# mLSTM state updates in one go ahead of the taps, and a start with halved weight chunks, two queues and two more banks

## The diff under test

VectorE adds all eight of a head's state updates right after the sample output, ahead of the taps; TensorE's order of the products stays. The first two weight chunks are loaded and split in two halves. The norm's gains and the first two of four pieces of x are asked for on ScalarE's queue, the other two on SyncE's. The first layer's fourth and fifth tile use banks 6 and 7, and the norm's matmuls move from the third tile into the fourth.

```diff
--- before.py
+++ after.py
@@ -54,6 +54,8 @@
 DECAY_DVE = (1, 4)
 WARM = 6
 PIECES_X = 4
+HALVED = 2
+HEAD_START = {3: 6, 4: 7}
 OWN_LAST = (5, 6, 7)
 SLOTS = 5
 SSLOTS = 11
@@ -151,7 +153,10 @@
 
     def tile(t):
         phase = TILES[t][0]
-        use(t, (t - START[phase]) % (3 if phase in ("even", "odd") else 4))
+        if t in HEAD_START:
+            use(t, HEAD_START[t])
+        else:
+            use(t, (t - START[phase]) % (3 if phase in ("even", "odd") else 4))
 
     def out_tail(phase):
         for t in range(START[phase] + 4, START[phase] + KD):
@@ -188,7 +193,7 @@
             front("a", 0, "five")
             job("abc2", "act", "five")
         tile(t)
-        if t == T0 + 2:
+        if t == T0 + 3:
             job("norm0", "act", "five")
         if t - 1 in VALUE:
             job(f"v{VALUE.index(t - 1)}", "dve", "five")
@@ -525,6 +530,9 @@
         const_in, table_in, vec_in, gain_in = sem("const_in"), sem("table_in"), sem("vec_in"), sem("gain_in")
         sst_in, fst_in = sem("sst_in"), sem("fst_in")
         raw_in = [sem(f"raw_in{i}") for i in range(RING)]
+        half_in = [sem(f"half_in{i}") for i in range(HALVED)]
+        half_hi, half_lo = sem("half_hi"), sem("half_lo")
+        HALF = [slice(i * CHUNK * P // 2, (i + 1) * CHUNK * P // 2) for i in range(2)]
         st_in = [sem(f"st_in{i}") for i in range(SLOTS)]
         st_out = [sem(f"st_out{i}") for i in range(SLOTS)]
         sts_in = [sem(f"sts_in{i}") for i in range(SSLOTS)]
@@ -671,7 +679,11 @@
                     c = at[0]
                     if c >= RING:
                         sp.wait_ge(lo_ready, c - RING + 1)
-                    sp.dma_start(raw[:, c % RING, :], wts[c]).then_inc(raw_in[c % RING], 16)
+                    if c < HALVED:
+                        sp.dma_start(raw[:, c, HALF[0]], wts[c][:, HALF[0]]).then_inc(half_in[c], 16)
+                        sp.dma_start(raw[:, c, HALF[1]], wts[c][:, HALF[1]]).then_inc(raw_in[c], 16)
+                    else:
+                        sp.dma_start(raw[:, c % RING, :], wts[c]).then_inc(raw_in[c % RING], 16)
                     at[0] += 1
 
             def load(n):
@@ -736,8 +748,7 @@
                 sp.dma_start(sts[n % SSLOTS], h_in[b][:, g * GW:(g + 1) * GW]).then_inc(sts_in[n % SSLOTS], 16)
 
             stream(1)
-            sp.dma_start(vec[:, 0:KD], vecs[:, 0:KD]).then_inc(gain_in, 16)
-            for i in range(PIECES_X):
+            for i in range(PIECES_X // 2, PIECES_X):
                 piece = slice(i * KD // PIECES_X, (i + 1) * KD // PIECES_X)
                 sp.dma_start(xT[:, piece, :], xin[:, piece, :]).then_inc(x_in[i], 16)
             stream(2)
@@ -815,7 +826,9 @@
                     for t in ts:
                         out = mb(t)[:, 0:T]
                         c, pos = place(t, k)
-                        if k == k0 or pos == 0:
+                        if c < HALVED and k < CHUNK // 2:
+                            pe.wait_ge(half_lo, c + 1)
+                        elif k == k0 or pos == 0 or c < HALVED:
                             pe.wait_ge(lo_ready, c + 1)
                         xh, xl = rhs(k)
                         h = wh[:, c % RING, pos * P:(pos + 1) * P]
@@ -991,11 +1004,12 @@
                 mm(banks[0][:, 0:T], rstd[:, 0:P], rstd[:], start=True, stop=True)
             tiles([T0], operand_of(0), (xlo_ready, 0))
             tiles([T0 + 1], operand_of(0))
-            tiles([T0 + 2], operand_of(0), None, 0, 3)
+            tiles([T0 + 2], operand_of(0))
+            tiles([T0 + 3], operand_of(0), None, 0, 3)
             pe.wait_ge(const_in, 16)
             norm(0)
-            tiles([T0 + 2], operand_of(0), None, 3, KD)
-            for t in range(T0 + 3, T0 + BODY):
+            tiles([T0 + 3], operand_of(0), None, 3, KD)
+            for t in range(T0 + 4, T0 + BODY):
                 if t == COLS:
                     gate_columns()
                 if t == FRONT:
@@ -1412,14 +1426,27 @@
                 wait_tile_empty(eng, OG[i])
                 s.do(act(hF[:, i, :], hF[:, i, :], ACT.Sigmoid))
 
+            def split_half(c, half):
+
+                eng.wait_ge(half_in[c] if half == 0 else raw_in[c], 16)
+                s.do(act(wh[:, c, HALF[half]], raw[:, c, HALF[half]], ACT.Copy), hi_ready if half else half_hi)
+                at[0] += half
+
+            eng.dma_start(vec[:, 0:KD], vecs[:, 0:KD]).then_inc(gain_in, 16)
+            for i in range(PIECES_X // 2):
+                piece = slice(i * KD // PIECES_X, (i + 1) * KD // PIECES_X)
+                eng.dma_start(xT[:, piece, :], xin[:, piece, :]).then_inc(x_in[i], 16)
             log_and_exp()
-            split(0)
+            split_half(0, 0)
             eng.wait_ge(gain_in, 16)
             for i in range(KD):
                 if i % (KD // PIECES_X) == 0:
                     eng.wait_ge(x_in[i // (KD // PIECES_X)], 16)
                 s.do(act(hH[:, i, :], xT[:, i, :], ACT.Copy, scale=v("norm0", i)), xhi_ready)
-            split(1)
+                if i == 1:
+                    split_half(0, 1)
+            split_half(1, 0)
+            split_half(1, 1)
             for i in range(KD):
                 s.do(act(hF[:, i, :], xT[:, i, :], ACT.Square), sq_ready)
                 if i == 3:
@@ -1904,10 +1931,21 @@
                     scaled_rows(t, i, pad[:, i % 4, :], W1)
 
             do(nc.vector.memset(rstd[:], 0.0), blank)
-            split(0)
+            def split_half(c, half):
+
+                eng.wait_ge(hi_ready if half else half_hi, c + 1)
+                do(tt(wl[:, c, HALF[half]], raw[:, c, HALF[half]], wh[:, c, HALF[half]].bitcast(F32), ALU.subtract),
+                   lo_ready if half else half_lo)
+                at[0] += half
+
+            split_half(0, 0)
             eng.wait_ge(gain_in, 16)
             for i in range(KD):
                 low(0, i)
+                if i == 1:
+                    split_half(0, 1)
+            split_half(1, 0)
+            split_half(1, 1)
             split(2)
             for i in range(KD // 2 + 1, KD):
                 eng.wait_ge(sq_ready, i + 1)
@@ -1969,8 +2007,6 @@
                 if h == 0:
                     front("a", 0, 0)
                     value_a(7)
-                else:
-                    updates_a(h - 1, range(4, NB))
                 step_a(t + 1)
                 if h > 1:
                     back("a", h - 2)
@@ -1983,11 +2019,10 @@
                     normalise("a", h - 1, h - 1)
                 step_a(t + 3, taps=False)
                 sample_out_a(h)
-                updates_a(h, range(4))
+                updates_a(h, range(NB))
                 if h + 1 < AH:
                     taps_of(t + 1)
             step_a(T0 + FILL)
-            updates_a(AH - 1, range(4, NB))
             taps_of(T0 + FILL - 3)
 
             def masked_scores(g):
```

## What the kernel has to compute

```python
h = rmsnorm(x, norm_mix_g[layer])
p = h @ w_in                     # q, k, v, gates, og | z, xbc, dt
# per mLSTM head (4 heads, dk 128, dv 256) and sample:
num = einsum(s, v) + einsum(q, C) * w_prev
C_new = C * decay + einsum('bshd,bshv->bhdv', k * g, v)   # the state update
ya = head_norm(h, g) * sigmoid(og)
xbc = silu(causal_dwconv(xbc, conv0, conv_w, conv_b))     # width 4: the taps
...
out = concatenate([ya, yb]) @ w_out
```

## The kernel as it stood

| what | before |
|---|---|
| median of the runs | 1013.66 us |
| the profiled execution: its time, its span | 1012.27 us, 1010.5 us |
| TensorE busy (matmul) | 979.3 us, 97% |
| VectorE busy | 752.2 us, 74% |
| ScalarE busy | 568.3 us, 56% |
| GpSimd busy | 380.8 us, 38% |
| mean granted TensorE clock | 0.987 |
| the 16 DMA engines, mean rate | 175 GB/s |

### Profiler output for the unedited kernel

How to read it: one execution, slowest core, us unless ns; L and a number is a source line. 1 busy time by engine, 2 the same in 40 slices (tenths; PEclk the granted TensorE clock), 3 DMA queues, 4 the chain that set the end, 5 groups by cost and what they waited for, 6 DMA issues and landing times.

```text
span 1010.5 us, 19184 instructions
## 1 busy us (share of the span) xinstructions
PE 979.3 (97%) x7240; PEld 931.1 (92%) x7240; DVE 752.2 (74%) x1338; ACT 568.3 (56%) x960; POOL 380.8 (38%) x597
## 2 busy tenths in 40 slices
PE   8999999989999999999999999999999999999996
PEld 7998887766799999999999989998989999999995
DVE  6886898986767999984458757777665799998543
ACT  6637676854456666664443465666545666555531
POOL 3112241441115777760016512222311477777101
PEclk9999999999899999999999999999999999999998
DMA  8563554526464554445547637666644454444541
GB/s 306 190 235 125 177 174 158 201 105 196 148 215 167 168 167 167 164 147 195 167 138 232 227 132 219 209 199 206 209 143 168 159 169 167 163 162 164 193 136 47
DMA packets 65260, 177.22 MB, mean 175 GB/s; under 512 B 6080, under 2 KB 24512, under 8 KB 65168
## 3 DMA queue, kind: packets, MB, share of 16 engines
q1 hardware_dynamic: 64880, 174.86, 52.1%
q0 software_dynamic: 288, 1.12, 0.3%
HBM read 154.92 MB, written 21.05 MB: 174 GB/s over the span
## 4 chain that ended last, share of the span: by engine, by line
PE 85%; DVE 8%; ACT 3%; issue 2%; DMA 2%; SPq 1%; DVEq 0%; ACTq 0%
PE bank L823 25%; PE bank L825 24%; PE bank L824 24%; DVE wl L1660 2%; DMA raw<-wts 2%; PE bank L879 1%; ACT wh L1254 1%; PE bank L1192 1%; PE bank L1160 1%; DVE E L2063 1%; PE bank L1122 1%; DVE cy L1787 1%; DVE st L1950 1%; PE bank L891 1%; PE bank L1166 0%
## 5 line engine op out<-in xcount | busy, mean ns | idle before, releaser
L1254 ACT ACTIVATE wh<-raw 128x1024 fp32r<-128x1024 f32 x257 | 270.7, 1057 | 297.0 <-PE bank L825 286.0
L1660 DVE TENSOR_TENSOR wl<-raw,wh 128x1024 fp32r<-128x1024 f32 x257 | 316.0, 1233 | 158.7 <-ACT wh L1254 156.8
L823 PE MATMUL bank<-hH,wh 128*128 128x288 f32 x1160 | 350.4, 302 | 3.9 <-DVE wl L1660 2.1
L824 PE MATMUL bank<-hL,wh 128*128 128x288 f32 x1160 | 342.4, 295 | 0.0
L825 PE MATMUL bank<-hH,wl 128*128 128x288 f32 x1160 | 341.5, 294 | 0.0
L823 PEld LDWEIGHTS bank<-hH,wh 128*128 128x128 f32 x1160 | 218.1, 188 | 7.2 <-DVE wl L1660 2.5
L824 PEld LDWEIGHTS bank<-hL,wh 128*128 128x128 f32 x1160 | 218.3, 188 | 0.8
L825 PEld LDWEIGHTS bank<-hH,wl 128*128 128x128 f32 x1160 | 218.5, 188 | 0.0
L1787 DVE SCALAR_TENSOR_TENSOR cy<-pad,vec,cy 128x304 f32<-128x304 f32 (+1 forms) x212 | 144.4, 682 | 4.5 <-ACT cy L1302 0.6
L2254 POOL COPY pad<-fst 128x16 f32<-128x16 f32 x88 | 94.4, 1077 | 67.4 <-DVE cy L1787 67.4
L823 PE MATMUL bank<-upH,wh 128*128 128x288 f32 x352 | 104.4, 297 | 0.0
(11 more groups left out here) (341 smaller groups left out, 1612.8 us busy)
## 6 DMA issues: line engine op xcount, KB each, us to landing
raw<-wts SPq DMA_DIRECT2D x257, 512.0 KB, 3.3
st<-r_in SPq DMA_DIRECT2D x9, 512.0 KB, 7.3
r_out<-st SPq DMA_DIRECT2D x9, 512.0 KB, 4.5
st<-c_in SPq DMA_DIRECT2D x8, 514.0 KB, 6.6
c_out<-st SPq DMA_DIRECT2D x8, 514.0 KB, 5.1
sts<-h_in SPq DMA_DIRECT2D x12, 256.0 KB, 5.4
h_out<-sts SPq DMA_DIRECT2D x12, 256.0 KB, 2.3
st3r<-r_in SPq DMA_DIRECT2D x4, 512.0 KB, 6.3
```

Source lines behind the costliest of these rows:

```text
L823: mm(out, h, xh, start=(k == 0), stop=False)
L824: mm(out, h, xl, start=False, stop=False)
L1254: s.do(act(wh[:, c % RING, :], raw[:, c % RING, :], ACT.Copy), hi_ready)
L1660: do(tt(wl[:, c % RING, :], raw[:, c % RING, :], wh[:, c % RING, :].bitcast(F32), ALU.subtract), lo_ready)
```

## Expected

A loop of VectorE and ScalarE was taken to set the heads' pace, not TensorE. A 1.3 us loss in the heads and 1.0 to 1.5 us kept at the start cancel: 1013.3 us, no change, range 1010.3 to 1016.3 us.

## Timing with the edit

Run time stayed within half a per cent, up by 0.31%.

| what | before | after |
|---|---|---|
| median of the runs of the comparison | 1013.73 us | 1016.82 us |
| ratio, 95% interval | | 1.0031, 1.0020 to 1.0043 |
| the profiled execution: its time, its span | 1012.27, 1010.5 us | 1017.44, 1015.5 us |
| TensorE busy (matmul) | 979.3 us, 97% | 983.7 us, 97% |
| VectorE busy | 752.2 us, 74% | 748.6 us, 74% |

The change made the kernel about 3.1 us slower (2.0 to 4.3 us by the interval). The page's first part says almost nothing of it: VectorE is even busy for 3.6 us less. The loss is in waits, and shows where the same work of the two kernels is laid side by side. The next table has start times in the two profiled executions.

The account below looks back on a forecast made before the run.

Parts of the forecast that it names:

- 1.0 to 1.5 us of the faster start would be kept: Start: of tiles begun 1.5 us sooner, 1.0 to 1.5 us survives the norm's later matmuls and carries to the heads.
- halves and a second queue would start the first two tiles 1.5 us sooner: Start: split chunks and a second queue shorten TensorE's chunk waits of 1.06 and 1.44 us; both tiles start 1.5 us sooner.
- the heads lose 1.3 us: mLSTM heads: updates delay the gate tile's evacuation 1.1 us, then 0.2 to 0.5 us twice; 0.4 us returns; 1.3 us lost.
- the last term: After the last head: 0.4 us of idle VectorE time is used, reducing the heads' loss.
- updates run beside GpSimd while taps wait: Head boundaries: updates read one PSUM operand and run beside GpSimd's 1.90 us; taps, with both operands in SBUF, wait.
- The strongest way to be slower: Head boundaries: updates stall beside GpSimd like taps, adding three times 1.64 us, to 1017 us; any slower result had chance 0.25.

## Afterwards

### Why the prediction was wrong

The change made the kernel about 3.1 us slower (ratio 1.0031, 1.0020 to 1.0043), where no change was forecast, 1013.3 us with a range to 1016.3 us. The main cause of the miss is the start, where the norm's matmuls were moved back by one tile. The forecast set a gain there of 1.0 to 1.5 us against a loss of 1.3 us in the heads; the loss came, 1.5 us in the profile, and the start lost too, 1.8 us. (On the median of 1013.66 us the forecast's own terms add up to 1013.5 to 1014.0 us, not 1013.3 us; that is far less than the miss.)

- **The step that failed: that 1.0 to 1.5 us of the faster start would be kept, since TensorE is busy without gaps from there to the heads.** The cause is the norm's matmuls, which the change moves from the third tile into the fourth. Although the fourth tile began 1.63 us sooner, the norm's matmuls came 2.58 us later (19.07 against 16.49 us). All that stands next in VectorE's program comes behind the norm's result: it began to evacuate tiles at 21.37 instead of 18.79 us, with four tiles and four weight halves to catch up on. Before, it caught up and had 0.62 us of idle time left at the gates' rows; now it reached them at 28.00 instead of 26.12 us, 1.88 us late. That delay went through the gates' arithmetic to a bank that TensorE needed for the tenth tile, and from there on TensorE ran 1.86 us late. Its stream without gaps was no proof of a bound: VectorE's bank was free at the very moment it was needed (its evacuation ran from 38.17 to 38.63 us, the tile began at 38.69 us), so TensorE had no slack against VectorE to give. With the norm's move alone, in the kernel before, the tenth tile came 2.54 us later and the kernel was about 3.5 us slower (ratio 1.0035, 1.0022 to 1.0048). With the new start but the norm back in the third tile the loss was gone (ratio 0.9993, 0.9985 to 1.0002). The faster start gave back only part of that: the tenth tile was 2.54 us late with the old start, and 1.86 us with the new one. The forecast named the move and the fifth chunk that waits behind it, and took off at most 0.5 us for them, where the move took 2.54 us: it counted what TensorE can do, and did not follow the norm's result through VectorE.
- **That halves and a second queue would start the first two tiles 1.5 us sooner.** The first came 0.15 us sooner and the second 0.92 us (0.55 and 0.93 us by the means of four profiles with the old start and three with the new). ScalarE had split the first half chunk by 4.52 us, and then waited 0.98 us, until 5.51 us, for x to land; before, it began with x at 5.63 us. The DMA engines had a busy share of 1.02 between 3 and 6 us and moved 371 GB/s; before, they had 0.94 and moved 291 GB/s, so there was little idle time left for a second queue to fill. The Trainium skill, DMA: Bandwidth & Descriptors, section "Issuing engines are not separate DMA queues", says that transfers started by different engines end up on the same 16 DMA engines and interleave; the trace agrees, by that busy share and that wait. Even a tile started much sooner would probably have bought little, since the norm also waits for the sum of squares on VectorE: with the norm in its old place and the new start its second matmul came only 0.36 us sooner.
- **That the heads lose 1.3 us, as VectorE and ScalarE set their pace and not TensorE.** Right in mechanism and near in size, in part by luck. The forecast had 1.1, then 0.2 to 0.5 twice, and 0.4 us back from idle VectorE time behind the last head; the lag grew by 1.12, 0.44 and 0.46 us and 0.49 us came back, 1.5 us in all. But the last term has another source: with the new start and the updates in the old order that idle time was gone as well, and the third head took 0.54 us longer instead (22.85 against 22.31 us). Only the sum is the new order's: 74.06 us from the first sample output to the first z tile, against 72.5 us in all four profiles with the old order. With the new order of the updates alone the kernel took about 1.9 us more (ratio 1.0019, 1.0011 to 1.0028). TensorE's 3.3 us of waits for the updates disappeared and bought nothing by themselves. When VectorE, with the updates still in one go and the start of before, evacuated the gate tile before the taps, the kernel was about 2.7 us faster than before (ratio 0.9973, 0.9961 to 0.9985): at the head boundaries ScalarE's second sigmoid, that of the gate tile, no longer waited, so the next weight half, which ScalarE makes behind it and VectorE waits for, came sooner.
- **That updates run beside GpSimd while taps wait.** Right. Eight updates took 3.21 us, four had taken 1.64 us, with GpSimd's key expansion of 1.90 us beginning under the last of them; three taps took 2.36 us when they met only its last 0.6 us, 3.48 us when they met it in full and 1.69 us alone. The Trainium skill, SBUF — State Buffer, section "Who interferes with whom", says that a VectorE instruction with at most one input in SBUF, outside the two-port performance modes, does not contend with GpSimd, and that one with two contends with a GpSimd instruction that reads SBUF. The trace agrees by these times, since an update reads PSUM and SBUF, a tap reads SBUF twice, and the key expansion reads SBUF. The strongest way to be slower that the forecast named, updates stalled beside GpSimd at three times 1.64 us, did not happen; that its 1017 us lie near the measured time is coincidence.

### What to carry to other kernels

Where one small result (a norm's scale) opens the work of two other engines, its place in TensorE's order can be worth more than tiles begun sooner (here 2.5 us against 0.7 us): follow the result to the next bank that must come free, and only then count what the earlier start gives. An engine that waits for a bank may only show that a loop of two others sets the pace; removing its wait gave nothing here until that loop became shorter. When work is moved ahead in an in-order engine, look at each consumer of what now stands behind it, and let the piece that another engine waits for go first.

### What the runs showed of the hardware that was not expected

Kernels with the same first instructions did not begin alike. The first tile's matmuls started at 6.87 us in the profiled execution of the kernel before, and at 7.41, 7.79 and 7.25 us in those with the norm's move alone, with the new order of the updates alone, and with the gate tile ahead of the taps, all with the old start. What differed was when x landed: ScalarE began with it at 5.63, 6.18, 6.56 and 6.03 us, and the first matmul came 1.2 us behind it each time. With half of x on the second queue it began at 5.51, 5.60 and 5.57 us in the three profiles there are. Part of the difference can last: with the new order of the updates alone the tenth tile began at 39.05 us, and with the gate tile ahead of the taps at 38.52 us, instead of 38.69 us, with nothing changed up to there. So a single profile cannot settle a difference of 0.3 us in the start.

In all four profiles with the old order of the updates the granted clock fell once in the heads to 0.50, its level of 1.2 GHz, behind a wait of TensorE for the second four updates: of 1.74 us in the kernel before (the wait ended at 153.66 us; the clock was 0.50 from 154.5 to 157.5 us), of 1.61 us in the one with the new start alone (133.34 us, and 0.50 from 135.0 to 137.5 us). Not each such wait was followed by a fall: in the kernel before, one of 1.61 us that ended at 131.37 us was not. In the three profiles with the new order those waits are gone, and the clock was 1.00 from 100 to 180 us. At this clock the heads took 74.06 us up to the first z tile with the new order alone and 69.85 us with the gate tile ahead of the taps, so the clock does not explain that difference. What the fall cost the old order's 72.5 us was not measured.
